# A hybrid attention block on 8 cores: five stages run one after another, or laid into each other by a list scheduler at build time

## What was changed

The merged kernel puts attention steps and other steps (a "y" list) into one instruction list in proportion to their estimated cost (`merge`), and the scheduler reorders it within a window of 700 instructions, with new cost figures and a choice of VectorE or ScalarE for evacuations. Attention goes by blocks of 512 own queries (j); block j needs only the first j+1 quarters of K and V. So block 0 runs beside the projections of the second quarter, and so on; block 3 runs beside the output stage of blocks 0 to 2, whose last part runs beside the first MLP matmuls. The own rows are put first in each tile of 128 by a permutation on input, and their normalised columns are copied from the shared ones. K and V come in pieces of 2048 tokens, V and the stores by head pairs, the rotary key once for all heads. There are two score buffers, two accumulators and two PSUM banks for other work. The gates use tanh in two of four blocks and exp, ln, exp in the others; the forget logits become 8 columns of another projection and their running sum a matmul with a triangle. Weights come in packed layouts.

```diff
+RESCHED_SEGS = (0, 1)
+EPS = 1e-6
+PH_END = (0, 0.92, 0.95, 0.97)
+ACT_BIAS = (0.0, 300.0, 500.0, 700.0, 1500.0, 0.0)
...
-RESCHED_SEGS = (0, 1, 3, 4)
...
+WINDOW = 700
+LAT = 170.0
+DMA_RATE = 230.0
+DMA_FIX = 1900.0
...
+        if alt is not None:
+            i.alt = (alt[0], _snap(alt[1]), _cost(alt[0], False, alt[2]), alt[3])
...
+                for k in ready[e]:
+                    if k >= lim:
+                        continue
+                    st = depready[k]
+                    if ops[k].dma and hl > st:
+                        st = hl
+                    if st < ef:
+                        st = ef
+                    if ops[k].alt is not None and ops[k].alt[0] == e:
+                        st += ops[k].alt[3]
+                    if cand is None or (st, k) < cand:
+                        cand = (st, k)
+                best[e] = cand
...
+                if e == a[0]:
+                    i.eng, i.fn, i.cost = a[0], a[1], a[2]
+                    st -= a[3]
+                i.alt = None
...
+    KTf = dscr("KTf", [512, S], BF16).ap()
+    KFX = dscr("KFX", [48, S], BF16)
+    KTm = dscr("KTm", [512, S], BF16).ap()
+    KR = dscr("KR", [32, S], BF16).ap()
+    Vf = dscr("Vf", [4, 128, 64 * 130], BF16).ap()
+    Vm = dscr("Vm", [4, 128, 64 * 130], BF16).ap()
+    QTf = dscr("QTf", [512, NOWN], BF16).ap()
+    QFX = dscr("QFX", [48, NOWN], BF16)
...
+                P.op("dve", fd, reads, writes, cow, n=nd, alt=("act", fa, n, ACT_BIAS[act_phase[0]]))
...
+        SP = [esPS.enter_context(nc.psum_tensor(f"sp{k}", [128, 1024], F32)) for k in range(2)]
+        OA = [esPS.enter_context(nc.psum_tensor(f"oa{k}", [128, 512], F32)) for k in range(2)]
+        YB = [esPS.enter_context(nc.psum_tensor(f"yb{k}", [128, 512], F32)) for k in range(2)]
...
+        NKV = 3
+        NVV = 2
+        NQ = 4
...
+        pieces = [(j, pr, q, a) for j in range(4) for pr in range(8) for q in range(j + 1) for a in range(2)]
+        piece_no = {pc: k for k, pc in enumerate(pieces)}
+        loaded = [0, 0]
...
+            Km, tKm, Kx, tKx, dx = (KTm, t_Km, KR[:, cols], t_KR, 96) if mixer == 0 else (KTf, t_Kf, bass.AP(KFX, h * S + q * 2048, [[8 * S, 6], [1, 2048]]), t_Kx, 70)
+            P.dma("sp", lambda e: e.dma_start(out=KT[0:64, s_, :], in_=Km[h * 64:(h + 1) * 64, cols]), [tKm[q]], [k_toks[s_]])
+            P.dma("sp", lambda e: e.dma_start(out=KT[64:dx, s_, :], in_=Kx), [tKx[q]], [], [k_toks[s_]])
+            if a == 0:
+                vs = (k // 2) % NVV
+                Vs, tV = (Vm, t_Vm) if mixer == 0 else (Vf, t_Vf)
+                P.dma("sp", lambda e: e.dma_start(out=VV[:, vs, :], in_=Vs[pr % 4, :, q * 2080:(q + 1) * 2080]), [tV[q]], [v_toks[vs]])
...
+        def qk_exp(j, pr, q, a, grp, first, last):
+            mixer = pr // 4
+            dk = 96 if mixer == 0 else 70
+            scale = float(96 ** -0.5) if mixer == 0 else 0.125
+            qs = q_slot(j, pr, a)
+            pn = piece_no[(j, pr, q, a)]
+            ks = pn % NKV
+            sp_i[0] += 1
+            sp = sp_i[0] % 2
+            st = sp_toks[sp]
+            loads_upto(pn, len(pieces))
+            tot = 0
+            for bi, bank in enumerate(grp):
+                off = 0
+                for ki, (kb, c0, N, win) in enumerate(bank):
+                    P.op("pe", lambda e: e.matmul(SP[sp][:, bi * 512 + off:bi * 512 + off + N], lhsT=KT[0:dk, ks, (kb % 16) * 128:(kb % 16 + 1) * 128],
+                                                  rhs=QQ[0:dk, qs, c0:c0 + N], start=(ki == 0), stop=(not win)),
+                         [k_toks[ks], q_toks[qs]], ([st[bi]] if ki == 0 else []), ([] if ki == 0 else [st[bi]]), n=N)
+                    off += N
+                if bank[0][3]:
+                    nb = len(bank)
+                    mo = bass.AP(SP[sp], bi * 512, [[1024, 128], [bank[0][2], nb], [1, 32]])
+                    P.op("pe", lambda e: e.matmul(mo, lhsT=ident[:], rhs=maskT[:, 0:32 * nb].rearrange("p (a b) -> p a b", a=nb),
+                                                  start=False, stop=True), [t_ident, t_mask], [], [st[bi]], n=64)
+                tot += off
+            pt_, pttok = PT_ring.next()
+            P.op("act", lambda e: e.activation(out=PT[:, pt_, 0:tot], in_=SP[sp][:, 0:tot], func=AF.Exp, scale=scale), st[0:len(grp)], [pttok], n=tot)
+            infl.append((j, pr, q, a, grp, pt_, pttok, first, last))
...
+        def pv():
+            j, pr, q, a, grp, pt_, pttok, first, last = infl.pop(0)
+            mixer, h = pr // 4, 2 * (pr % 4) + a
+            u = mixer * 8 + h
+            otok = oa_toks[a]
+            pn = piece_no[(j, pr, q, a)]
+            vs = (pn // 2) % NVV
+            for bi, bank in enumerate(grp):
+                off = bi * 512
+                for ki, (kb, c0, N, win) in enumerate(bank):
+                    st_ = first and bi == ki == 0
+                    sp_ = last and bi == len(grp) - 1 and ki == len(bank) - 1
+                    vo = ((kb % 16) * 2 + a) * 65
+                    P.op("pe", lambda e: e.matmul(OA[a][0:65, c0:c0 + N], lhsT=VV[:, vs, vo:vo + 65], rhs=PT[:, pt_, off:off + N],
+                                                  start=st_, stop=sp_), [pttok, v_toks[vs]], [otok], n=N)
+                    off += N
+            loads_upto(pn + NKV - 1, piece_lim[0])
...
+        def x_steps(j):
+            out = []
+            for pr in range(8):
+                for q in range(j + 1):
+                    groups = piece_groups(j, q)
+                    for a in range(2):
+                        for gi, grp in enumerate(groups):
+                            cols = sum(b[2] for bank in grp for b in bank)
+
+                            def step(pr=pr, q=q, a=a, grp=grp, first=(q == 0 and gi == 0), last=(q == j and gi == len(groups) - 1)):
+                                qk_exp(j, pr, q, a, grp, first, last)
+                                if len(infl) > LAG:
+                                    pv()
+                            out.append((2 * cols / 2.4, step))
+            return out
...
+        def merge(xs, ys, delay=0.0, end=0.97, after_y=None):
+            tx, ty = sum(c for c, _ in xs), sum(c for c, _ in ys)
+            i = k = 0
+            dx, dy = 0.0, 0.0
+            while i < len(xs) or k < len(ys):
+                if k == len(ys) and after_y is not None:
+                    after_y()
+                    after_y = None
+                fx = 2.0 if i >= len(xs) else (dx - delay * tx) / ((end - delay) * tx)
+                fy = 3.0 if k >= len(ys) else dy / ty
+                if fy <= fx:
+                    dy += ys[k][0]
+                    ys[k][1]()
+                    k += 1
+                else:
+                    dx += xs[i][0]
+                    xs[i][1]()
+                    i += 1
...
+        def own_cols(c, t):
+            fst = c % 4 == 0 and t == 0
+            P.op("pool", lambda e: e.tensor_copy(out=hTo[:, :, (c % 4) * 128 + t * 32:(c % 4) * 128 + (t + 1) * 32], in_=hT[:, c % 2, :, t * 128:t * 128 + 32]),
+                 [hT_toks[c % 2][t]], ([t_hTo] if fst else []), ([] if fst else [t_hTo]), n=256)
...
+            K_, V_, U_, C_ = 1.75, 1.75, 0.25, 0.65
+            s0 = [(C_, lambda t=t: ckr_mm(t)) for t in range(4)] + [(0.0, ckn_norm), (0.0, f_log), (0.0, rope_k), (K_, lambda: kproj(0))]
+            s1 = [(K_, lambda: kproj(1)), (K_, lambda: kproj(2)), (0.3, ckn_T), (K_, lambda: kproj(3)), (0.4, f_cum)]
+            s2 = [(V_, lambda: vproj(0)), (U_, lambda: ukproj(0)), (U_, lambda: ukproj(1)), (V_, lambda: vproj(1)), (0.3, krot_T), (U_, lambda: ukproj(2)), (U_, lambda: ukproj(3))]
+            s3 = [(V_, lambda: vproj(2)), (0.6, f_T), (U_, lambda: uvproj(0)), (U_, lambda: uvproj(1)), (V_, lambda: vproj(3)), (U_, lambda: uvproj(2)), (U_, lambda: uvproj(3))]
+            return [s0, s1, s2, s3]
...
+                if hf and k in (0, 3):
+                    P.op("act", lambda e: e.activation(out=eg[:, ek, :], in_=eg[:, ek, :], func=AF.Tanh, scale=0.5), [etk], [etk], n=1024)
+                    sk, stok = sgst_ring.next()
+                    P.op("dve", lambda e: e.tensor_scalar(out=sgst[:, sk, :], in0=eg[:, ek, :], scalar1=0.5, scalar2=0.5, op0=ALU.mult, op1=ALU.add), [etk], [stok], n=640)
+                elif hf:
+                    P.op("act", lambda e: e.activation(out=eg[:, ek, :], in_=eg[:, ek, :], func=AF.Exp, scale=-1.0), [etk], [etk], n=1024)
+                    P.op("act", lambda e: e.activation(out=eg[:, ek, :], in_=eg[:, ek, :], func=AF.Ln, bias=cst[:, 1:2]), [etk, t_cst], [etk], n=1024)
+                    sk, stok = sgst_ring.next()
+                    P.op("act", lambda e: e.activation(out=sgst[:, sk, :], in_=eg[:, ek, :], func=AF.Exp, scale=-1.0), [etk], [stok], n=1024)
...
+            if p % 4 or p == 0:
+                yl += y_steps(p) + own
+                continue
+            qs_, gs_ = qst[p // 4 - 1]
+            last = qs_[-1]
+            if p == 4:
```

(275 more changed lines are left out.)

1679 lines of the change are left out of this document (756 added, 923 removed).

## The program it belongs to

```python
h = rms_norm(x, ln_pre_mix[l])
z = jnp.einsum('bsd,de->bse', h, w_in[l]) + b_in[l]  # (B,S,4008)
(c_q, c_kv, k_r, fq, fk, fv, f_logit, ga_logit, gb_logit) = jnp.split(z, split_idx, axis=-1)
# mixer A: multi-head latent attention, 8 heads, 64 + 32 rotary dimensions
q_full = split_heads(rms_norm(c_q, q_a_norm[l]) @ w_uq[l], 8)          # last 32 dims get rope
c_kv = rms_norm(c_kv, kv_a_norm[l])
k_nope, v_mla = split_heads(c_kv @ w_uk[l], 8), split_heads(c_kv @ w_uv[l], 8)
k_rot = rope(k_r[:, None, :, :], positions)                            # one for all heads
o_mla = causal_block_attention(q_mla, k_mla, v_mla, 96 ** -0.5)
y_mla = merge_heads(o_mla) @ w_o_mla[l]
# mixer B: forgetting attention, 8 heads of 64; logit + F_t - F_s
log_f_cum = jnp.cumsum(jax.nn.log_sigmoid(f_logit), axis=1).transpose(0, 2, 1)
o_fox = causal_block_attention(q_fox, k_fox, v_fox, 64 ** -0.5, log_f_cum)
y_fox = merge_heads(o_fox) @ w_o_fox[l]
merged = jax.nn.sigmoid(ga_logit) * y_mla + jax.nn.sigmoid(gb_logit) * y_fox
x = x + rms_norm(merged @ w_out[l], ln_post_mix[l])
h2 = rms_norm(x, ln_pre_mlp[l])
m = jnp.square(jax.nn.relu(h2 @ w_ff1[l])) @ w_ff2[l]                  # 1024 -> 4096 -> 1024
x = x + rms_norm(m, ln_post_mlp[l])
```

## The kernel as it stood

| | value |
|---|---|
| median of three runs | 2445.32 us |
| the profiled execution's own time | 2435.05 us |
| its span on the slowest core | 2432.9 us |
| TensorE (matmul) busy | 2131.3 us, 88% |
| ScalarE busy | 1554.2 us, 64% |
| VectorE busy | 612.9 us, 25% |
| GpSimd busy | 393.3 us, 16% |
| DMA | 262.41 MB, mean 108 GB/s |
| granted TensorE clock, slowest core | 0.945 |

### One profiled run, no edit

How to read it: one execution, slowest core, us unless ns; L and a number is a source line. 1 busy time by engine, 2 the same in 40 slices (tenths; PEclk the granted TensorE clock), 3 DMA queues, 4 the chain that set the end, 5 groups by cost and what they waited for, 6 DMA issues and landing times.

```text
span 2432.9 us, 39470 instructions; the slowest of 8 cores (2388.0 to 2432.9 us)
## 1 busy us (share of the span) xinstructions
PE 2131.3 (88%) x11944; PEld 1027.3 (42%) x11944; DVE 612.9 (25%) x1147; ACT 1554.2 (64%) x2499; POOL 393.3 (16%) x490
## 2 busy tenths in 40 slices
PE   3979769878969979999999999999366859999998
PEld 2544445434534434444444444444122324444443
DVE  4767457644210000000000000000156521101011
ACT  4756546558649979999999999999312422222131
POOL 3233222300021100000000000000034522212131
PEclk9999889979989989999999999999779979999999
DMA  7999998943259982222111111110378661110101
GB/s 152 186 179 182 166 179 189 192 143 97 81 132 194 146 157 60 60 60 60 51 51 51 51 51 51 50 50 9 115 186 224 200 244 36 52 53 35 70 18 52
DMA packets 130928, 262.41 MB, mean 108 GB/s; under 512 B 21786, under 2 KB 69620, under 8 KB 129188
## 3 DMA queue, kind: packets, MB, share of 16 engines
q1 hardware_dynamic: 108772, 206.84, 32.6%
q0 software_dynamic: 21952, 53.06, 13.8%
HBM read 207.41 MB, written 94.83 MB: 124 GB/s over the span
## 4 chain that ended last, share of the span: by engine, by line
PE 75%; DMA 15%; issue 3%; DVE 2%; SPq 2%; ACT 2%; POOL 1%; another core or an unknown queue 1%; POOLq 0%; DVEq 0%; ACTq 0%
PE oa L1121 20%; PE sp L1094 19%; PE pd L1301 9%; PE pd L1318 9%; PE pa L928 4%; PE pa L638 3%; PE pa L649 3%; DMA rbc<-RDN 3%; DMA xt<-xb 2%; DMA Vf<-vst 2%; DMA WGb<-w_in 2%; PE pa L832 1%; DMA KTm<-knst 1%; PE pt L465 1%; DMA VV<-Vm 1%
## 5 line engine op out<-in xcount | busy, mean ns | idle before, releaser
L1107 ACT ACTIVATE PT<-sp 128x1024 bf16<-128x1024 f32 (+1 forms) x1088 | 964.5, 1083 | 33.9 <-PE oa L1121 26.6
L1094 PE MATMUL sp<-QQ,KT 96*128 96x512 bf16 (+23 forms) x2560 | 638.6, 340 | 20.3 <-DMA wof<-w_o_fox 20.2
L1121 PE MATMUL oa<-PT,VV 128*65 128x512 bf16 (+15 forms) x2560 | 630.4, 340 | 24.0 <-DMA VV<-Vm 18.0
L1121 PEld LDWEIGHTS oa<-PT,VV 128*65 128x65 bf16 x2560 | 195.8, 110 | 327.2 <-issue 288.3
L1094 PEld LDWEIGHTS sp<-QQ,KT 96*128 96x128 bf16 (+1 forms) x2560 | 233.5, 98 | 230.2 <-issue 25.7
L1056 DVE COPY osb<-oa 65x512 f32<-65x512 f32 x64 | 44.0, 687 | 985.5 <-PE sp L1094 485.2
L1301 PE MATMUL pd<-h2T,wff 128*128 128x512 bf16 x1024 | 223.7, 381 | 12.6 <-DMA wff<-FF2b 12.6
L1318 PE MATMUL pd<-wff,aT 128*128 128x512 bf16 x1024 | 221.7, 379 | 0.0
L1211 POOL TENSOR_TENSOR mgT<-mtmp 128x512 bf16<-128x512 f32 x32 | 45.5, 1433 | 933.5 <-DMA rbc<-RDN 899.1
L1304 ACT ACTIVATE rl<-pd 128x512 bf16<-128x512 f32 x128 | 76.4, 597 | 159.9 <-PE pd L1301 137.7
L1301 PEld LDWEIGHTS pd<-h2T,wff 128*128 128x128 bf16 x1024 | 100.6, 98 | 134.9 <-issue 15.5
(11 more groups left out here) (176 smaller groups left out, 2106.1 us busy)
## 6 DMA issues: line engine op xcount, KB each, us to landing
xt<-xb SPq DMA_DIRECT2D x64, 512.0 KB
KT<-KTm SPq DMA_DIRECT2D x32, 384.0 KB
KT<-KTf SPq DMA_DIRECT2D x32, 280.0 KB
Vf<-vst SPq DMA_DIRECT2D x16, 520.0 KB
Vm<-vmst POOLq DMA_DIRECT2D x16, 520.0 KB, 14.1
VV<-Vm SPq DMA_DIRECT2D x16, 520.0 KB
VV<-Vf SPq DMA_DIRECT2D x16, 520.0 KB
KTf<-kst SPq DMA_DIRECT2D x128, 64.0 KB
```

The lines of the kernel that those rows point to most:

```text
L1094: P.op("pe", lambda e: e.matmul(SP[sp][:, bi * 512 + off:bi * 512 + off + N], lhsT=KT[0:dk, s_, kb * 128:(kb + 1) * 128], rhs=QQ[0:dk, s_, ...
L1107: P.op("act", lambda e: e.activation(out=dst, in_=src, func=AF.Exp, scale=scale), [sptok], [pttok])
L1121: P.op("pe", lambda e: e.matmul(OA[ok][0:65, c0:c0 + N], lhsT=VV[:, s_, kb * 65:(kb + 1) * 65], rhs=PT[:, pt_, off:off + N], start=st_, st ...
```

## Measured

Change in run time: -11.0%.

The changed kernel takes 2179.45 and 2177.12 us, against 2445.32 before: a ratio of 0.8905, interval 0.8875 to 0.8935, or 266 us less. The profiled execution took 2179.45 us; its slowest core has a span of 2177.9 us.

A forecast was written before the change was run, and what follows sets the result against it. TensorE was taken to bound the kernel nearly everywhere: 2131 us busy less 43 is 2088, with about 2.5% back by clock 2035; idle time of 50 and 60 us gives 2145 us, 8 in 10 between 2070 and 2250.

The forecast's parts named there:

- The step on where time is lost: Projections (60 to 500 us) idle TensorE 75 us at clock 0.92; output stage (1800 to 2020) 63 at 0.86; attention little.
- The idle time that stays: TensorE idle in the merged kernel: 50 us at the start, 60 where TensorE and ScalarE wait for each other.
- TensorE's busy time: Whole kernel: 2131 us falls to 2088 by work removed, then to 2035 by a faster clock.
- The work removed: Own rows' second norm and transposes (a fifth of 62.7 us) and forget-gate matmuls (30.2 us): some 43 us of TensorE.
- The clock, the third term: Fed TensorE keeps 0.97 to 0.99 instead of 0.86 to 0.92 in projections and output stage; about 2.5% comes back.
- The strongest way to the other side: Late norm or K/V pieces stop scores and exponentials; 20% lost over about 1350 us, clock falls: 2460 us; slower 0.04.
- The point on DMA: K/V stores shrink, rotary key stored once instead of eight times, so the DMA engines should no longer fill.

## Looking back

### Why the prediction was right

**The main cause.** The kernel got 266 us faster because the stages that left TensorE idle and slow now run inside attention, in an order that the list scheduler worked out. The same program with the stages one after another took 2600.57 us, 156 more than the kernel before; laid into each other it takes 2179.45. So the interleaving is worth 421 us, and the 266 us are what is left of it after the 156 by which the unmerged program is slower than the kernel before, about 80 of them by its two score buffers. Some 254 to 263 of the 421 us belong to the output stage beside the last attention block (with that merge alone undone the kernel took 2433.37 and 2442.57 us); by the traces some 124 belong to the projections beside the first three blocks and 38 to the last output stage beside the MLP. Both sides of a merge gain. With the exponentials cut to half of their columns the stages apart took 2452.17 us (one run) and together 2147.08, 305 apart. So by estimate the other 116 of the 421 us are the pacing of attention by its exponentials, which other matmuls now fill. The Trainium skill, "Perfetto Trace Analysis", section "Optimization Strategy", says that where the most contended engine changes over time, interleaving the regimes may help. The runs here agree, with 2600.57 us apart and 2179.45 together.

**The step on where time is lost: right, but read too small.** The prediction read 75 idle us at a clock of 0.92 in the projections and 63 at 0.86 in the output stage. It took the stretch from 900 to 1800 us as attention alone, where little is free; but attention ended at 1727 us, and the 73 us behind it are output stage too, 51 of them idle, at a clock of 0.64. The sum goes by the whole kernel's busy time and doesn't suffer from it. After the change the stretch of projections with attention has TensorE busy 1011 of 1040 us, that of the output stage with attention 447 of 460, both at 0.99.

**The idle time that stays: right in sum, in part by luck.** It was put at 50 us at the start and 60 for two nearly full engines that wait for each other; the trace has 110 us, 58 of them in the first 200 us. But only 17 of the other 52 are waits for exponentials; the rest of those waits stands in busy time, as the next term shows. The load behind the term was read well on one side: from 203 to 1696 us ScalarE is busy 1209 us, where some 1215 were expected, and TensorE 1452, where some 1300 were.

**TensorE's busy time: forecast 2035 us, measured 2068, and this is the miss of 34 us.** Two terms were mis-sized. The work removed was put at 43 us, but the forget gate came back as small matmuls (transposes with 24 output rows, and fp32 ones with a triangle and with ones) of 9.2 + 6.0 + 5.4 = 21 us, so the net is about 22. And the pacing by exponentials was looked for in idle time, while most of it hides in busy time: with exponentials over half of their columns the kernel took 2147 us, 32 less, and TensorE's busy time fell by 28 us with the same matmuls. The clock, the third term, by estimate gave back more than the 53 us forecast: with half exponentials the busy time is 2040, so 2131 - 22 - 2040 = 69 us came back, if nothing else moved it. That last part was not isolated.

**The strongest way to the other side: did not come, but both halves of it are real.** It named two score buffers and a fixed order built on modelled costs. Two score buffers in the kernel before cost it about 80 us (ratio 1.0314), all in attention alone, where the stretch grew from 1000 to 1081 us. Beside other work the whole pacing by exponentials costs about 32 us. The fixed order did not stop attention; it is what the gain needs: without the scheduler's reordering, which here also left every choice of evacuation on VectorE, the kernel took 2818 us in one run, and ScalarE stood up to 46 us before a late norm with the exponentials behind it. The clock did not fall under denser work; it rose to 0.99.

**The point on DMA: half right.** The DMA engines no longer fill: their busy share is 0.60 and 0.66 in the two merged stretches, and TensorE's waits for K and V are a few us. But the bytes rose from 262 to 309 MB. The prediction counted smaller stores (94.83 to 89.06 MB written) and not that K and V are now read once for each query block (207.41 to 255.16 MB read).

**What stays open.** The 156 us by which the program with its stages apart is slower than the kernel before are placed, and explained in part. By stages of the two traces, projections take 62 us less there, attention 100 more and what follows it 119 more. Of the attention's 100, about 80 are the score buffers, measured in the kernel before. Why output stage and MLP take 119 more was not isolated; single buffers for three tiles where there were two are a guess. What of the 62 us is the work removed and what the new order and banks stays open, and so do the gates by tanh, the packed weights, the window of 700 instructions, and how much of the 639 us without the scheduler is the placing of evacuations. The merged order without the scheduler (2818 us, one run) is slower than the stages apart with it (2600.57); the stages apart without it were not run.

### What to carry to other kernels

When one stage is paced by ScalarE and another by latencies, price the interleaving as the sum of TensorE's work at full clock plus what can't be covered at the start. Then subtract nothing for the leaner stages until they were counted: the new small matmuls took back half of the TensorE time that was removed. Measure separately what the interleaving takes away from each stage, here a third score buffer that was worth 80 us alone and, by estimate, no more than the 32 us of all pacing by exponentials once other work stood between. And have the order worked out with latencies in view: merged lists alone were slower than no merge at all with a scheduler.

### What the runs showed of the hardware that was not expected

- Busy time of TensorE contains waits. The same matmuls of attention were busy 975.41 us in a stretch of 1000 and 1020.58 in one of 1081, with one score buffer fewer, both at a clock of 0.99. Of the 81 us lost only 36 show as idle. A recorded matmul stayed as long as it was (340 and 340 ns on average for scores and outputs, then 339 and 341), so what grew is the time that they cover together: they overlap less. The Trainium skill, "Perfetto Trace Analysis", section "Identifying the Most-Contended Engine", says that matmul busy time is a poor measure of the distance to roofline; the trace agrees, with these numbers.
- A stage that keeps TensorE busy 42% of the time (117 of 280 us) was granted 0.68 of full speed over it, a mean over its two levels of 1.2 and 2.4 GHz (0.50 from 1300 to 1340 us, where TensorE had no matmul). The same stage beside attention had 0.99. Its matmuls are slowed as well as spaced: the output projections of 512 columns had a recorded mean of 405 to 478 ns there, by group, and 379 to 387 beside attention.
- Recorded exponentials got shorter (1083 to 985 ns) while the kernel got slower: with fewer buffers they overlap far less, so the mean of one instruction pointed the wrong way.
